# A hybrid attention layer in one kernel: two more products and two more heads in split parts, and the softmax sums of the local attention in other places of VectorE's order

**Profiler page.** The page is one execution under the profiler, slowest core; times in us unless marked ns, Lnnn a source line. Parts: engine busy times, 40 slices in busy tenths (PEclk is TensorE's granted clock), DMA queues, the critical chain, the costliest instruction groups (busy, mean ns, idle before and its releaser), DMA issues.

```text
span 1110.4 us, 14742 instructions
## 1 busy us (share of the span) xinstructions
PE 1103.0 (99%) x5184; PEld 900.1 (81%) x5184; DVE 569.6 (51%) x862; ACT 421.5 (38%) x730; POOL 143.8 (13%) x112
## 2 busy tenths in 40 slices
PE   9999999999999999999999999999999999999998
PEld 7888888888888887777778788888888888888896
DVE  6643344443445535865777654546443344434454
ACT  7322123322225424676756533444221223212243
POOL 0211011100113201321000002231110011100111
PEclk9999999999999999999999999999999999999999
DMA  7235322332224222152322222222233323322222
GB/s 266 85 99 122 107 95 94 95 95 94 96 78 129 95 97 74 32 121 86 102 70 77 76 95 95 95 95 95 94 95 99 104 100 94 95 95 95 85 86 76
DMA packets 35181, 107.73 MB, mean 97 GB/s; under 512 B 4272, under 2 KB 7504, under 8 KB 35136
## 3 DMA queue, kind: packets, MB, share of 16 engines
q1 hardware_dynamic: 34512, 105.82, 29.5%
q0 software_dynamic: 192, 0.78, 0.7%
q10 hardware_dynamic: 432, 0.54, 0.1%
HBM read 102.29 MB, written 2.88 MB: 95 GB/s over the span
## 4 chain that ended last, share of the span: by engine, by line
PE 98%; ACT 1%; DVE 0%; issue 0%; POOL 0%; DVEq 0%; POOLq 0%; ACTq 0%
PE bank L1484 29%; PE bank L1486 29%; PE bank L1485 29%; PE bank L1682 1%; PE bank L1706 1%; PE bank L1631 1%; PE bank L1692 1%; PE bank L1646 1%; PE bank L1850 1%; PE bank L1851 1%; PE bank L1852 1%; PE bank L1870 0%; PE bank L1868 0%; PE bank L1869 0%; PE bank L1654 0%; PE bank L1615 0%
## 5 line engine op out<-in xcount | busy, mean ns | idle before, releaser
L668 ACT ACTIVATE w_hi<-staged 128x1024 fp32r<-128x1024 f32 x182 | 193.1, 1061 | 542.3 <-PE bank L1486 542.1
L1484 PE MATMUL bank<-xg_hi,w_hi 128*128 128x512 f32 x1000 | 393.8, 394 | 0.3 <-ACT km L864 0.3
L1486 PE MATMUL bank<-xg_hi,w_lo 128*128 128x512 f32 x1000 | 389.5, 389 | 0.0
L1485 PE MATMUL bank<-xg_lo,w_hi 128*128 128x512 f32 x1000 | 389.4, 389 | 0.0
L1008 DVE TENSOR_TENSOR w_lo<-staged,w_hi 128x1024 fp32r<-128x1024 f32 x182 | 223.8, 1230 | 103.6 <-ACT w_hi L668 103.6
L1484 PEld LDWEIGHTS bank<-xg_hi,w_hi 128*128 128x128 f32 x1000 | 187.7, 188 | 44.5 <-issue 6.0
L1486 PEld LDWEIGHTS bank<-xg_hi,w_lo 128*128 128x128 f32 x1000 | 187.7, 188 | 39.4
L1485 PEld LDWEIGHTS bank<-xg_lo,w_hi 128*128 128x128 f32 x1000 | 187.8, 188 | 38.7 <-issue 0.7
L567 POOL TENSOR_TENSOR h_lo<-hid,h_hi 128x512 f32 x44 | 70.6, 1605 | 590.5 <-ACT h_hi L691 534.9
L1484 PE MATMUL bank<-h_hi,w_hi 128*128 128x512 f32 x304 | 118.4, 389 | 0.2 <-POOL h_lo L567 0.2
L1485 PE MATMUL bank<-h_lo,w_hi 128*128 128x512 f32 x304 | 118.3, 389 | 0.0
(11 more groups left out here) (222 smaller groups left out, 1038.8 us busy)
## 6 DMA issues: line engine op xcount, KB each, us to landing
staged<-in_ffn_w SPq DMA_DIRECT2D x118, 512.0 KB, 3.3
staged<-in_w_gate SPq DMA_DIRECT2D x16, 512.0 KB, 4.4
staged<-in_w_in SPq DMA_DIRECT2D x15, 512.0 KB, 3.3
staged<-in_ffn_w SPq DMA_DIRECT2D x16, 384.0 KB, 3.2
staged<-in_w_ob SPq DMA_DIRECT2D x8, 512.0 KB, 3.3
staged<-in_w_out SPq DMA_DIRECT2D x8, 512.0 KB, 3.3
x<-in_x_t SPq DMA_DIRECT2D x8, 256.0 KB, 4.6
staged<-in_w_oa SPq DMA_DIRECT2D x4, 512.0 KB, 3.3
```

Source lines behind the costliest of these rows:

```text
L668: nc.scalar.activation(w_hi[:, u % SPLIT, :], staged[:, u % STAGED, :], ACT.Copy).then_inc(hi_done, 1)
L1484: nc.tensor.matmul(o, wh, hi, start=start, stop=False)
L1485: nc.tensor.matmul(o, wh, lo, start=False, stop=False)
L1486: return nc.tensor.matmul(o, wl, hi, start=False, stop=stop)
```

**Timings so far.**

| what | value |
|---|---|
| time, median of 3 runs | 1111.97 us (1111.8 to 1112.28) |
| profiled execution, its own time | 1112.14 us |
| span of its trace | 1110.4 us |
| TensorE matmul (PE) busy | 1103.0 us, 99% |
| VectorE (DVE) busy | 569.6 us, 51% |
| ScalarE (ACT) busy | 421.5 us, 38% |
| GpSimd (POOL) busy | 143.8 us, 13% |
| granted TensorE clock | 1.00 of full speed |
| chain that ended last | PE 98%, ACT 1% |

**Computes.**

```python
def rms_norm(x, g):
    y = x * lax.rsqrt(jnp.mean(x * x, axis=-1, keepdims=True) + EPS)
    return y * g
...
def mla_attention(c_q, c_kv, k_pe, cos, sin, q_norm, w_uq, kv_norm, w_ukv):
    q = (rms_norm(c_q, q_norm) @ w_uq).reshape(B, S, MLA_HEADS, MLA_NOPE_DIM + MLA_ROPE_DIM)
    q_nope, q_pe = q[..., :MLA_NOPE_DIM], q[..., MLA_NOPE_DIM:]
    kv = (rms_norm(c_kv, kv_norm) @ w_ukv).reshape(B, S, MLA_HEADS, MLA_NOPE_DIM + MLA_V_DIM)
    k_nope, v = kv[..., :MLA_NOPE_DIM], kv[..., MLA_NOPE_DIM:]
    q_pe = apply_rope(q_pe, cos[:, None, :], sin[:, None, :])
    k_pe = apply_rope(k_pe, cos, sin)
    for i in range(S // Q_BLOCK):        # block-causal, blocks of 128 queries
        logits = (q_nope . k_nope + q_pe . k_pe) * scale, masked by chunks of 64
        p = jax.nn.softmax(logits, axis=-1)
        outs.append(einsum(p, v[:, :q1]))
...
def swa_attention(q, k, v, rel_bias, sinks):   # 8 chunks of 64 queries, each with 128 banded keys
    logits = einsum(q, kb) * (SWA_HEAD_DIM ** -0.5) + rel_bias
    logits = jnp.where(valid, logits, NEG_INF)
    m = jnp.maximum(jnp.max(logits, axis=-1, keepdims=True), sink)
    p = jnp.exp(logits - m)
    denom = jnp.sum(p, axis=-1, keepdims=True) + jnp.exp(sink - m)
    return einsum(p / denom, vb)
...
    x = x + 0.5 * swiglu(rms_norm(x, ffn1_norm[l]), ffn1_w1[l], ffn1_w3[l], ffn1_w2[l])
    h = rms_norm(x, mix_norm[l])
    c_q, c_kv, k_pe, q_s, k_s, v_s = jnp.split(h @ w_in[l], IN_SPLIT_POINTS, axis=-1)
    y_mla = mla_attention(...) @ w_o_mla[l]
    y_swa = swa_attention(q_s, k_s, v_s, rel_bias, swa_sinks[l]) @ w_o_swa[l]
    g_mla, g_swa = jnp.split(jax.nn.sigmoid(h @ w_gate[l]), N_BRANCHES, axis=-1)
    x = x + (g_mla * y_mla + g_swa * y_swa) @ w_out[l]
    x = x + 0.5 * swiglu(rms_norm(x, ffn2_norm[l]), ffn2_w1[l], ffn2_w3[l], ffn2_w2[l])
return rms_norm(x, final_norm)
```

**Change tried.**

- The sum of the key/value latent's squares and the turn of the rotary key are made from two fp32r products each. New pieces `("squares", 0, "kv")` and `("turned", 0, "kpe")` round the operands on ScalarE and subtract on VectorE, into tiles of `query_lo` that are free at the time.
- Heads 0 and 1 have their scores in parts too (`SPLIT_HEADS`). The rounding and the remainders of a head stand earlier in ScalarE's and VectorE's order.
- In the local attention, `normalise(n - 1)` of every even step n - 1 stands inside the next odd step, between its maximum and its minimum; before, only that of step 0 did.
- In the first chunk the bias is added to the valid half of the keys alone, and the memset of the other half isn't waited for by itself.
- In the plan: the split of the `uk` weights is a piece of its own slot, `("uk", 2, 0)` is read ahead of the exponentials, the sum of the query latent's squares stands behind two remainders, and the five early tanh pieces go to slots 14, 14, 14, 19 and 20.
- In the latent attention the weight splits (`split_next`) stand at another place of ScalarE's and VectorE's order.

```diff
 WARM, WARM_COLS = 5, 256
-AHEAD_OF_EXP = (("uk", 1, 0),)
...
-EARLY_GATES = 5
+AHEAD_OF_EXP = (("uk", 1, 0), ("uk", 2, 0))
...
+EARLY_GATES, TANH_SLOTS = 5, (14, 14, 14, 19, 20)
 GATE_SLOTS = (2, 5, 16, 4, 0) + tuple(range(6, 16)) + (1,)
...
             [("latent", 1, 1)],
-            [("kpe", 0, 0)] + halves("latent", 2),
+            [("kpe", 0, 0)] + halves("latent", 2) + [("squares", 0, "kv"), ("turned", 0, "kpe")],
             [("sum", 0, "kv"), ("latent", 3, 0)],
...
             [("newton", 0, "kv"), ("scale", 0, "kv"), ("gate", 0, 1), ("round", 0, "kv"), ("latent", 4, 0)],
-            [("rest", 0, "kv"), ("latent", 4, 1)],
+            [("rest", 0, "kv"), ("latent", 4, 1), ("split", 0, "uk")],
             halves("gate", 1) + [("uk", 0, 0)],
             [("uk", 1, 0), ("uk", 2, 0)],
-            [("sum", 0, "q"), ("rest", 3, "q"), ("rest", 4, "q"), ("uk", 3, 0), ("gate", 2, 0)],
+            [("rest", 3, "q"), ("rest", 4, "q"), ("uk", 3, 0), ("sum", 0, "q"), ("gate", 2, 0)],
             [("gate", 2, 1)],
...
             [("uv", 0, 0)],
-            [("tanh", 0, "gate"), ("tanh", 1, "gate"), ("uv", 1, 0), ("uv", 2, 0)],
-            [("tanh", t, "gate") for t in range(2, EARLY_GATES)] + [("uv", 3, 0)]]
+            [("uv", 1, 0), ("uv", 2, 0)],
+            [("uv", 3, 0)]]
     todo = [("uq", t, 0) for t in range(2, 6)]
...
     plan[-1] += todo[at:]
+    for t in range(EARLY_GATES):
+        plan[TANH_SLOTS[t]].insert(0, ("tanh", t, "gate"))
     return plan
...
         one_made, acc_hi_done, acc_lo_done = sem("one_made"), sem("acc_hi_done"), sem("acc_lo_done")
+        kv_hi_done, kv_lo_done = sem("kv_hi_done"), sem("kv_lo_done")
+        rot_hi_done, rot_lo_done = sem("rot_hi_done"), sem("rot_lo_done")
         lat_log, lat_rooted, lat_step, lat_scaled = sem("lat_log"), sem("lat_rooted"), sem("lat_step"), sem("lat_scaled")
...
         PLAN = fillers()
+        EARLY_SUMS = range(1, W_STEPS, 2)
         END_SUM = 6
...
-        SPLIT_HEADS = range(2, MH)
+        SPLIT_HEADS = range(MH)
...
                     split_hi(u + UNIT_AT[part, t])
+                elif kind == "squares":
+                    act.wait_ge(acc_done, sq_base[NORM_KV + 1])
+                    nc.scalar.activation(query_lo[:, 0, :], acc[:, NORM_KV % 2, :], ACT.Copy).then_inc(kv_hi_done, 1)
+                elif kind == "turned":
+                    act.wait_ge(const_in, 16 * 5)
+                    nc.scalar.activation(query_lo[:, 4, 0:P], turn_sb[:, :], ACT.Copy)
+                    act.wait_ge(grp_read, g + GROUP_AT["kpe", 0] + 1)
+                    nc.scalar.activation(query_lo[:, 2, :], rot[:, :], ACT.Copy).then_inc(rot_hi_done, 1)
                 elif kind == "round":
...
                 read_transposed(n)
-                split_next(PLAN[n])
+                if n < W_STEPS:
+                    split_next(PLAN[n])
                 if n >= 1:
...
                         filler(*piece)
+                if n + 2 == first_step(1):
+                    head_hi(1)
                 if (n % 2 == 0 or n + 2 >= W_STEPS) and n + 2 < STEPS:
                     exponentials(n + 2)
+                for h in SPLIT_HEADS:
+                    if h != 1 and n + 2 == first_step(h):
+                        head_hi(h)
+                if n >= W_STEPS:
+                    split_next(PLAN[n])
                 for piece in PLAN[n]:
...
                         filler(*piece)
-                for h in SPLIT_HEADS:
-                    if n + 2 == first_step(h):
-                        head_hi(h)
             split_next(PLAN[STEPS])
...
                     tiles = b[:, :].rearrange("p (t k) -> p t k", t=4)
-                    done(nc.vector.tensor_tensor(tiles, tiles, bias[:, :, kv, :], ALU.add))
+                    first = CHUNK if c == 0 else 0
                     if c == 0:
-                        done(nc.vector.memset(tiles[:, :, 0:CHUNK], NEG))
+                        nc.vector.memset(tiles[:, :, 0:CHUNK], NEG)
+                    done(nc.vector.tensor_tensor(tiles[:, :, first:], tiles[:, :, first:], bias[:, :, kv, first:], ALU.add))
                     done(nc.vector.tensor_reduce(smax[:, n % 2, :], tiles, AX.X, ALU.max, negate=True))
-                    if n == 1:
-                        normalise(0)
+                    if n in EARLY_SUMS:
+                        normalise(n - 1)
                     done(nc.vector.tensor_tensor(nmax[:, n % 2, :], smax[:, n % 2, :], sink_neg[:, kv, :], ALU.min))
...
                     split_lo(u + UNIT_AT[part, t])
+                elif kind == "squares":
+                    dve.wait_ge(kv_hi_done, 1)
+                    nc.vector.tensor_tensor(query_lo[:, 1, :], acc[:, NORM_KV % 2, :], query_lo[:, 0, :].bitcast(f32),
+                                            ALU.subtract).then_inc(kv_lo_done, 1)
+                elif kind == "turned":
+                    dve.wait_ge(rot_hi_done, 1)
+                    nc.vector.tensor_tensor(query_lo[:, 3, :], rot[:, :], query_lo[:, 2, :].bitcast(f32),
+                                            ALU.subtract).then_inc(rot_lo_done, 1)
                 elif kind == "newton":
...
             for n in range(STEPS):
-                if n + 1 < STEPS:
+                if n + 1 < STEPS and n + 2 not in EARLY_SUMS:
                     normalise(n + 1)
+                if n > W_STEPS:
+                    split_next(PLAN[n - 1])
                 if n + 2 < W_STEPS:
...
                 elif n + 2 < STEPS:
-                    scores(n + 2)
                     for h in SPLIT_HEADS:
...
                             head_lo(h)
-                    split_next(PLAN[n])
-                else:
-                    split_next(PLAN[n])
+                    scores(n + 2)
+                    if n < W_STEPS:
+                        split_next(PLAN[n])
                 for piece in PLAN[n + 1]:
                     filler(*piece)
+            split_next(PLAN[STEPS - 1])
             split_next(PLAN[STEPS])
...
                     pe.wait_ge(kpe_spread, 16)
-                if i == 0 or h not in SPLIT_HEADS:
+                if i == 0:
                     nc.tensor.matmul(b[:, 0:query_keys(i)], qm[:, h, norm_rows(i)], km[:, h, 0:query_keys(i)],
...
                     o = next_bank(gg)
-                    pe.wait_ge(grp_read, g + GROUP_AT["kpe", 0] + 1)
-                    nc.tensor.matmul(o[:, :], turn_sb[:, :], rot[:, :], start=True, stop=True)\
-                        .then_inc(grp_ready, 1)
+                    pe.wait_ge(rot_lo_done, 1)
+                    for of in range(2):
+                        last = nc.tensor.matmul(o[:, :], query_lo[:, 4, 0:P], query_lo[:, 2 + of, :], start=of == 0,
+                                                stop=of == 1)
+                    last.then_inc(grp_ready, 1)
                 elif kind == "gate":
                     half_product(u + UNIT_AT[kind, t], gg, part)
+                elif kind == "sum" and part == "kv":
+                    o = next_bank(gg)[:, :]
+                    pe.wait_ge(kv_lo_done, 1)
+                    nc.tensor.matmul(o, one_rounded[:, :], query_lo[:, 0, :], start=True, stop=False)
+                    nc.tensor.matmul(o, one_rounded[:, :], query_lo[:, 1, :], start=False, stop=True)\
+                        .then_inc(grp_ready, 1)
                 elif kind == "sum":
-                    (sum_all if part == "kv" else sum_squares)(LATENT[part][0], next_bank(gg), grp_ready)
+                    sum_squares(LATENT[part][0], next_bank(gg), grp_ready)
                 elif kind == "uk":
```

**Effect.** Run time stayed within half a per cent, up by 0.14%.

| | before | after |
|---|---|---|
| time, median of 15 runs | 1111.96 us (1111.6 to 1114.71) | 1113.84 us (1113.34 to 1114.8) |
| span of the profiled execution | 1110.4 us | 1111.9 us |
| TensorE's (PE) first product of the output projection of the latent attention | 632.41 us | 633.89 us |
| chain that ended last | PE 98%, ACT 1%, DVE 0%, issue 0% | PE 91%, DVE 4%, ACT 2%, issue 2% |

The ratio is 1.0014 with a 95% interval of 1.0008 to 1.0021: a little slower, by 1.9 us. Of the span's 1.5 us, all lies before 633.89 us, in the mixer.

What follows compares the result with a forecast made beforehand. TensorE was taken to bound the kernel in the whole mixer. Products saving 1.5 us and 0.2 us from the orders gave 1110.2 us, 1.7 us less, with a range of 1108.4 to 1111.9 us.

Steps and rivals of the forecast that it cites:

- The saved products: TensorE in the mixer: fp32r products save 0.4 us in the latent's sum, 0.4 in the rotary turn, 0.7 for heads 0 and 1.
- all the orders: Mixer: reordered sums, tanhs and splits return little more than 0.4 us of open idle time; counted as 0.2 us.
- hidden stalls: TensorE's first products of each three: 3.8 us extra over 224, all explained by some forty changes at 0.11 us, so few stalls.
- The way to the other side: Remainders of sum, turn or head late behind a latent's eviction; TensorE waits 1 to 2 us at several places: 1114.5; slower 0.08.

**Why the prediction was wrong.**

Predicted were 1110.2 us, 1.7 us less than before, with a range of 1108.4 to 1111.9 us; measured were 1113.84 us against 1111.96. A step below is one pass of the attention loop: steps 0 to 15 are the local attention, steps 16 to 47 the latent attention, each for one head and one block of queries.

- **The main cause.** The kernel became 1.9 us slower because in the latent attention the remainders of the weights and of the heads now stand ahead of VectorE's maxima, with the weights' rounding on ScalarE behind an exponential, so that the next exponentials came late. At four places TensorE then waited for ScalarE: 3.3 us in sum, against 1.97 us that the new products and orders had saved by then. With only the weight splits put back to their old places, on ScalarE and on VectorE, the waits vanished and the kernel took 1110.38 us against 1111.93 before and 1113.84 with the whole change. No run separates the rounding's 1.05 us from the remainder's 1.23 us; both lie in the chain that delays the exponential.
- **The two kinds of wait.** One wait of 1.0 us, before step 24, comes from the splits' place alone: moving only the splits in the old kernel gave 1113.18 us, 1.25 us more, with that wait as the only new one. There TensorE waits for ScalarE's copy of the transposed probabilities, which stands behind the late exponential and behind a head's two roundings. The three at steps 27, 35 and 43, 2.3 us together, need both moves: with the order of heads 2 to 7 alone put back they were gone and the time was 1111.51 us.
- **Two moves that don't add up.** At step 27 the exponential ended 1.93 us before TensorE needed its bank in the old kernel. With the heads' move alone (the changed kernel with the splits put back) 1.43 us of this were left, with the splits' move alone (the heads put back) 0.95 us. Each move puts 1.2 us of subtraction ahead of a maximum and was covered. With both, in series, with ScalarE's roundings behind its exponentials between them, the exponential began 1.73 us later than with the splits' move alone, which is 0.8 us more than there was. Slots 27, 35 and 43 of the plan (its lists of products that fill TensorE's time between the parts of a step) are empty, so the scores that wait for the late exponential stand right behind the transposes before. Slots 31 and 39 are empty too and no wait shows there, and the wait before step 24 comes behind a slot with twelve products; no run changed the plan, so that the empty slot is needed is an argument and not shown.
- **The saved products: right.** The prediction took 0.4 us for the key/value latent's sum, 0.4 us for the turn and 0.7 us for heads 0 and 1. The sum gave 0.38 us from its start to the second product behind it, the turn 0.30 us in the same way (0.39 from the start of the transposes ahead of it), and heads 0 and 1 gave 0.75 us (1.22 us ahead at step 15, 1.97 at step 21): 1.4 to 1.5 us of 1.5. The rest of the lead, about 0.5 us where the prediction had 0.2 for all the orders, is there mostly at step 0 already, behind the shorter work on the first chunk; 0.2 us of it is no more than traces differ by there. So without the splits' move the kernel took 1110.38 us, close to the predicted 1110.2. The Trainium skill, "FP8 and Floating Point Precision", section "TensorE Precision Notes", says that true fp32 takes four passes through the array. The traces come near this: 0.86 us from the start of a plain 512-column product of head 1's scores to the transposes behind it (539.47 to 540.33 us, kernel before) against 0.23 us for one fp32r product, 3.7 times.
- **The step that failed.** "So hidden stalls are few, and the reordered sums, tanhs and splits can return little": it asked what the new orders could give back and not what they could take, and counted them as 0.2 us of gain with no cost. That TensorE had no waits before was read as room; it only said that each exponential had been in time, not by how much. The orders cost 3.3 us of waits in its place.
- **The way to the other side** was named in kind (remainders late in VectorE's order, TensorE waiting at several places), with 1 to 2 us each, a total of 1114.5 us, and the low chance of 0.08. That this total lies near the 1113.84 us is luck in part: it named the sum's, the turn's and a head's remainder as late for their own products, behind an eviction, and none of those was waited for. What was late was what stood behind them, the maximum and the exponential. The moves of the splits and of the heads from behind the maximum to ahead of it, to which the prediction gave no cost, carried the result.
- **The sums between maximum and minimum: about nothing.** Put back alone, they gave 1113.52 us, within the noise of 1113.84. Their new place takes 0.65 us off one wait in the local attention, and small later delays, 0.46 us at step 7 and 0.3 us before step 8, take it back.
- **Why one order can't be judged by itself.** With only VectorE's split put back, the kernel took 1121.79 us: VectorE stood still for up to 1.88 us for ScalarE's rounding. In this run an engine that waited for one thing held back what stood behind it: a reciprocal of probabilities finished at 543.50 us began only at 545.72 us, behind the remainder. The Trainium skill says so of ScalarE, VectorE and GpSimd ("PSUM — Partial Sum Buffer", section "Engine vs sequencer instructions": their queues are strict FIFO), and this trace agrees.

**What to carry to other kernels.**

When TensorE is at 99% and a change reorders the engines beside it, don't stop at "no waits, so nothing to win": for each moved instruction, name what now stands behind it and follow that until it reaches TensorE, with the time by which it was early before. Two moves that are each covered may not be covered in series: here 1.93 us of margin became 1.43 and 0.95 us with one move each, and less than nothing with both. Where TensorE has little other work between two parts of a step, such a margin is worth reading first. Move a rounding and its remainder on the other engine together.

**What the runs showed of the hardware.**

A VectorE instruction on 128x4 elements, 0.16 us in most places, took 1.17 to 1.22 us at four places of the kernel after, where GpSimd had begun an addition of 512 columns about 0.1 us before. Two lines of its timeline; the small sum starts 0.12 us behind GpSimd's start and ends 0.01 us behind its end:
```profile
438.41 1.28 POOL L556 TENSOR_TENSOR acc<-acc,sq 128x512 f32<-128x512 f32 x1 [3.98 <-ACT sq L678]
...
438.53 1.17 DVE L1253 TENSOR_TENSOR den<-den,sinkd 128x4 f32<-128x4 f32 x1
```
The Trainium skill, "SBUF — State Buffer", section "Who interferes with whom", says that a VectorE instruction with two SBUF inputs contends with a GpSimd instruction that reads SBUF; this trace agrees at these places. A GpSimd instruction on 128x4 elements, shown as 1.04 us long at 494.51 us, held up neither of two such VectorE instructions that began inside it (0.16 and 0.17 us). None of this is what the change's loss comes from: GpSimd has no work between 523 and 634 us.
